# A hybrid attention layer on eight cores: other waits ahead of the second pair's keys, one gate unit moved, one SiLU moved

### What does this kernel compute?

```python
def layer(x, mem):                                   # x (1, 1024, 2048), mem (1, 256, 2048), float32
    h = rmsnorm(x, norm_pre_w)
    dq, dk, dv, gq, gk, gv, g_lr, mq, gate = split(h @ w_in)
    a = dilated_attention(dq * 64 ** -0.5, dk, dv, rel_bias)       # 12 heads of 64
    o_gla = gla_attention(gq, gk, gv, log_alpha(g_lr), gla_norm_w)
    o_mem = memory_attention(mq * 64 ** -0.5, rmsnorm(mem), w_mem_kv)   # 4 heads
    mix = concatenate([a, o_gla, o_mem])
    y = (mix * silu(gate)) @ w_out
    return x + rmsnorm(y, norm_post_w)
```

### Which lines change?

The last `dv2` unit has five `g3` units behind it in place of four, and the one before it two in place of three. Before the first key matmul of `dk1`, TensorE waits for the remainders out of bank 0 only (`v_lo` 5), and for those out of bank 1 (`v_lo` 6) before its first matmul into that bank; it no longer waits there for bank 2. ScalarE does the SiLU of `g3` after it has rounded the first dilated queries, in place of at the end of `g3`.

```diff
-    counts = iter((2, 2, 2, 3, 3, 4) + (3, 3, 3, 3, 4) + (3, 3, 4, 2, 2, 2) + (3, 3, 3, 3, 4))
+    counts = iter((2, 2, 2, 3, 3, 4) + (3, 3, 3, 3, 4) + (3, 3, 4, 2, 2, 2) + (3, 3, 3, 2, 5))
@@ ScalarE
                     if att_step(u, k):
                         attention(*att_step(u, k))
+                    if name == "dk1" and k == AT_Q:
+                        evac("g3")
...
-                if u + 1 == END[name] and name in SEC_NO and name[0] != "o":
+                if u + 1 == END[name] and name in SEC_NO and name[0] != "o" and name != "g3":
                     evac(name)
@@ TensorE
                 if name == "dk1":
 
-                    pe.wait_ge(v_lo, 6)
-                    pe.wait_ge(evac_dve, SEC_NO["dv2"] + 1)
+                    pe.wait_ge(v_lo, 5)
...
-                    return key_products(pieces, whi, wlo, first, final)
+                    return key_products(pieces, whi, wlo, first, final, 6 if name == "dk1" else 0)
...
-            def key_products(pieces, whi, wlo, first, final):
+            def key_products(pieces, whi, wlo, first, final, second=0):
...
-                    for out_, thi, tlo, opens, closes in pieces:
+                    for at, (out_, thi, tlo, opens, closes) in enumerate(pieces):
+                        if first and n == 0 and at == 1 and second:
+                            pe.wait_ge(v_lo, second)
                         mm = pe.matmul(out_, wt, (thi, tlo)[part], start=first and n == 0 and opens, stop=final and n == len(passes) - 1 and closes)
```

### What does the profiler show before the change?

The page is one execution under the profiler, slowest core; times in us unless marked ns, Lnnn a source line. Parts: engine busy times, 40 slices in busy tenths (PEclk is TensorE's granted clock), DMA queues, the critical chain, the costliest instruction groups (busy, mean ns, idle before and its releaser), DMA issues.

```text
span 679.5 us, 10556 instructions; the slowest of 8 cores (670.8 to 679.5 us)
## 1 busy us (share of the span) xinstructions
PE 641.9 (94%) x3874; PEld 570.8 (84%) x3874; DVE 275.6 (41%) x473; ACT 354.8 (52%) x675; POOL 390.4 (57%) x333
## 2 busy tenths in 40 slices
PE   4898999899989999999999999999989999999894
PEld 3687988688878888888899989999979999989672
DVE  3798635435662222222402322411224243342687
ACT  4788646536854444444543645546454343343574
POOL 1443335546746566666555566567775576666473
PEclk9999999999989999999999999999989999999898
DMA  7998347876525555555544445546546443455681
GB/s 216 303 288 274 86 107 158 192 195 169 165 71 166 168 172 173 171 166 174 171 141 145 153 154 170 171 123 197 170 130 178 127 124 101 139 147 191 187 262 62
DMA packets 65350, 113.18 MB, mean 167 GB/s; under 512 B 11687, under 2 KB 17895, under 8 KB 65300
## 3 DMA queue, kind: packets, MB, share of 16 engines
q1 hardware_dynamic: 62608, 106.51, 53.1%
q0 software_dynamic: 2000, 4.79, 2.4%
q10 hardware_dynamic: 692, 1.22, 0.6%
HBM read 111.39 MB, written 6.99 MB: 174 GB/s over the span
## 4 chain that ended last, share of the span: by engine, by line
PE 78%; DVE 6%; ACT 6%; DMA 5%; issue 3%; SPq 1%; POOL 0%; DVEq 0%; ACTq 0%
PE ps L1471 23%; PE ps L1424 5%; PE ps L1425 5%; PE ps L1426 5%; PE ps L1406 4%; PE ps L1382 4%; PE ps L1381 4%; PE ps L1380 4%; PE ps L1410 4%; PE ps L1407 4%; DMA xtb<-in_x_t 3%; ACT w_hi L699 2%; DMA w_raw<-in_w_units 2%; PE ps L1601 1%; PE ps L1592 1%
## 5 line engine op out<-in xcount | busy, mean ns | idle before, releaser
L625 POOL TENSOR_TENSOR w_lo<-w_raw,w_hi 128x512 fp32r<-128x512 f32 x237 | 313.3, 1343 | 210.1 <-ACT w_hi L699 208.5
L699 ACT ACTIVATE w_hi<-w_raw 128x512 fp32r<-128x512 f32 (+1 forms) x314 | 187.3, 623 | 157.3 <-PE ps L1426 49.0
L1471 PE MATMUL ps<-hTa_hi,w_hi 128*128 128x352 f32 (+1 forms) x352 | 94.4, 350 | 1.5 <-DVEq L1072 1.3
L1001 DVE TENSOR_TENSOR w_lo<-w_raw,w_hi 128x512 fp32r<-128x512 f32 x61 | 57.3, 943 | 85.5 <-ACT w_hi L699 85.4
L1471 PE MATMUL ps<-hTa_lo,w_hi 128*128 128x352 f32 (+1 forms) x352 | 89.2, 335 | 0.0
L1424 PE MATMUL ps<-w_hi,hTa_hi 128*128 128x256 f32 x288 | 81.7, 284 | 0.6 <-POOL w_lo L625 0.5
L1471 PE MATMUL ps<-hTa_hi,w_lo 128*128 128x352 f32 (+1 forms) x320 | 81.0, 335 | 0.0
L1425 PE MATMUL ps<-w_lo,hTa_hi 128*128 128x256 f32 x288 | 80.5, 280 | 0.0
L1426 PE MATMUL ps<-w_hi,hTa_lo 128*128 128x256 f32 x288 | 80.4, 279 | 0.0
L1471 PEld LDWEIGHTS ps<-hTa_hi,w_hi 128*128 128x128 f32 x352 | 58.9, 193 | 7.2 <-DVE vhl L1108 1.7
L1471 PEld LDWEIGHTS ps<-hTa_lo,w_hi 128*128 128x128 f32 x352 | 59.4, 192 | 0.0
(11 more groups left out here) (252 smaller groups left out, 1210.4 us busy)
## 6 DMA issues: line engine op xcount, KB each, us to landing
w_raw<-in_w_units SPq DMA_DIRECT2D x274, 256.0 KB, 3.3
w_raw<-in_x_units SPq DMA_DIRECT2D x32, 256.0 KB, 2.8
xta<-in_x_t SPq DMA_DIRECT2D x16, 384.0 KB, 7.2
bias_tables<-bias_rows SPq DMA_DIRECT2D x12, 320.0 KB, 7.0
over_v<-in_w_units SPq DMA_DIRECT2D x14, 256.0 KB, 4.0
w_raw<-in_w_units SPq DMA_DIRECT2D x16, 192.0 KB, 8.2
tab<-bias_tables POOLq DMA_DIRECT2D x12, 256.0 KB, 3.6
xtb<-in_x_t SPq DMA_DIRECT2D x16, 128.0 KB, 9.2
```

The costliest lines, as they stand in the source:

```text
L625: pool.tensor_tensor(low(u), raw(u), r32(w_hi[:, u % PARTS, :]), ALU.subtract).then_inc(lo_pool, 1)
L699: act.activation(dst[:, 0:n], src[:, 0:n], ACT.Copy).then_inc(hi_done, 1)
L1471: mm = pe.matmul(out_, wt, (thi, tlo)[part], start=first and n == 0 and opens, stop=final and n == len(passes) - 1 and closes)
```

### What were the times without the change?

| | before |
|---|---|
| time, median of 3 runs | 680.13 us (679.43 to 692.8) |
| the profiled execution's own time | 681.24 us |
| its span, slowest core (core 5) | 679.5 us (cores 670.8 to 679.5) |
| mean granted clock of the cores | 0.984 to 0.989 |
| TensorE busy | 641.9 us, 94% |
| ScalarE busy | 354.8 us, 52% |
| VectorE busy | 275.6 us, 41% |
| GpSimd busy | 390.4 us, 57% |
| chain that ended last: TensorE | 78% |

### Did it help?

The edit saved 0.61% of the run time.

| | before | changed |
|---|---|---|
| time, median of 5 runs each | 680.89 us (679.43 to 692.8) | 675.95 us (674.26 to 715.77) |
| ratio, 95% interval | | 0.9939, 0.9915 to 0.9963 |
| profiled execution's own time | 681.24 us | 677.11 us |
| its span, slowest core | 679.5 us (core 5) | 675.3 us (core 2) |

The ratio is some 4 us less, 2.5 to 5.8 by the interval: smaller than 2%, but clear of noise. The ratios, and the times of single runs further down, leave out slow runs, those over 1.5% above the fastest of the same kernel: here 715.77 us (one die at a granted clock of 0.885), 692.8 and 690.83 us.

A forecast was written before the change was run, and what follows sets the result against it. The prediction took TensorE to bound this stretch and summed -1.7 us (logits' wait), -1.4 us (clock) and +0.1 us (keys) to -3.0 us. It forecast 677.2 us, range 674.8 to 680.2.

The forecast's parts named there:

- The first wait: Before the second pair's first keys: the 1.3 us stop stays, keys begin 0.1 us later, with another releaser.
- The second wait: Before the first dilated logits: queries rounded at about 496.5, ahead of the logits' turn at 498.2; 1.7 us gone.
- The clock: TensorE from 500 to 504 us: mean granted clock 0.65 costs 1.4 us; most of this half-speed stretch goes.
- The sum: Whole kernel: -1.7 - 1.4 + 0.1 = -3.0 us, carried because TensorE is busy to the end; 677.2 us.
- The way to the slower side: After the keys: clock falls anyway, later table loads and keys' late remainder delay pair 0's exponentials; 682 us, chance unstated.

### Why was the prediction right, and where a size was off?

**The main cause.** The time fell because ScalarE rounds the first dilated queries before it does the last gate SiLU. Before, two table loads of 1.28 us, the SiLU of 0.69 us and one unit's rounding stood ahead of the queries' rounding on ScalarE; TensorE stood still for 1.7 us at the first logits, and behind that stop its clock fell to half on seven of eight cores, which cost 1.5 to 1.7 us more. The items between the first table load and the queries' rounding, in the kernel before:

```profile
496.57 0.69 ACT L798 ACTIVATE sg<-ps,small 128x512 f32<-128x512 f32 x1
...
497.28 1.28 ACT L799 ACT_TABLE_LOAD   x1
...
498.57 0.63 ACT L699 ACTIVATE w_hi<-w_raw 128x512 fp32r<-128x512 f32 x1
```

With the SiLU moved alone, nothing else touched, the kernel took 0.9945 of the time before (0.9919 to 0.9971), against 0.9939 (0.9915 to 0.9963) for the whole change, and the stretch from the first gate SiLU to the first dilated values went from 125.3 to 125.8 us (124.2 on the one core whose clock held) to 122.0 to 122.5, against 122.3 to 122.7 for the whole change.

**The first wait: right.** The prediction said that the keys would stop as long as before, 0.1 us longer, because one more gate unit pushes the rounding of their first weight unit behind the eviction of the last values. Measured 1.47 us against 1.27, released by GpSimd in place of VectorE; counted from the first gate SiLU the keys began 0.1 us later. (The prediction put the end of the old eviction at 493.56, where the next rounding starts; by its row it ends at 493.71. Nothing here hangs on it.) With that unit rounded ahead of the eviction the stop was 0.2 us; with the gate unit back in its place 0.66 us. So the two parts of the change meant for the keys undo each other: the waits bank by bank take off some 0.6 us, the moved unit puts 0.8 us on.

**The second wait: right.** The prediction had the queries rounded 1.7 us ahead of the turn of the logits. They were rounded at 495.38 us, and the logits began 1.4 us later, at 496.83, without a wait. Nor did the exponentials suffer: with the table back, ScalarE still waited for the logits' minimum, 0.3 us on this core and 0.6 to 0.7 on the others.

**The clock: right, its size off.** The prediction took 1.4 us for the fall, 0.35 of the 4 us in one row. The fall goes on past that row: over 500 to 508 us the mean was 0.79, which is 1.7 us.

```profile
500.00:508.00 8.00, 8.00 (x34) 6.70 (x33) 1.24 (x3) 3.39 (x6) 4.82 (x5) 0.79 0.34 66
```

This is the term of the sum that was mis-sized. By the time from the first gate SiLU to the first dilated values a fall was a little cheaper: before, the seven cores with one took 1.5 us longer (median) than the one without. All of it came back, since no core's clock fell in this stretch in the changed kernel. The reason given, one stop left in place of two, holds for stops of up to 1.5 us only: with the SiLU ahead of the queries and the keys' stop cut to 0.2 us, the one stop of 2.6 us at the logits brought the clock down on seven of eight cores. And how much the clock gives back depends on how many cores it falls on, which no run here lets one forecast: with the SiLU left in its old place and the rest of the change made, stops of 1.5 and 1.3 us brought it down on three of eight cores, where before 1.3 and 1.7 us did so on seven. The Trainium skill, "TensorE: Matmul & The Clock Gate", section "What's actually happening", says that the gate follows how busy the array has been recently and knows two states, 1.2 and 2.4 GHz. By that rule two stops close to each other make a fall likelier. The rows agree as far as they go: 0.50 is the lower of the two levels, and in this stretch it came only behind a late start of the logits, though not on every core with the same stops.

**The sum.** Forecast 3.0 us, 677.2; the rows give 1.7 + 1.7 - 0.2 = 3.2 us, and the stretch from the first gate SiLU to the first dilated values moved by 3.1 (125.7 to 122.6, the medians of the eight cores). The median moved from 680.89 to 675.95 us. What lies between these 3 us and the ratio's 4.2 is within its interval of 2.5 to 5.8, and the traces show nothing of the change in it: the cores reached the first gate SiLU between 381.6 and 387.9 us before and between 379.7 and 386.7 after, in a part of the kernel that is the same in both. The way to the slower side, that the clock falls all the same and the later table loads push the exponentials back, did not happen.

**What the reading before left out.** The two stops were read as two costs that can be won one by one. They are not. While the SiLU stood ahead of the queries, the start of the logits was fixed by ScalarE, and whatever the keys saved was waited for there: the two stops were 1.3 + 1.7 us before, 0.7 + 2.3 with the waits bank by bank alone, 1.5 + 1.3 with waits and unit, 0.2 + 2.6 with the keys' unit rounded early as well. Only with the SiLU moved does a shorter stop of the keys show: from the first gate SiLU to the first dilated values 122.3 to 122.7 us became 121.0 to 121.6.

**What stays open.** Whether the shorter stops of the keys are worth anything in the whole time: the changed kernel with the gate unit in its old place took 0.9938 of the time before, with two units rounded ahead of the eviction 0.9931, and these cannot be told from 0.9939. Behind the first dilated values the cores of all eight kernels needed another 163.1 to 168.3 us, least where the clock did not fall some 120 us further on and most where it fell there for twice as long as usual (6.8 us in place of 3.4); that spread hides a gain of 0.9 or 1.1 us. Nor was it tried whether the clock falls behind a stop of the logits shorter than 1.3 us, or whether the keys' stop has a share in the fall: no kernel had a stop of 1.3 to 1.7 us at the logits and none at the keys.

### What carries over to other kernels?

Where one engine serves two consumers in a fixed order, look for the slow item with slack that stands ahead of the quick one without: the SiLU here was done 4.8 us before anything used it (497.26 against 502.03 us), and the queries behind it were waited for. Two waits one after the other may be one: follow each back to its releaser, and if the second's does not depend on the first stop's end, a gain in the first is lost in the second. And when a unit of work is moved in a pipelined order, check on which side of an eviction its neighbours' preparation comes to lie.

### What did the runs show of the hardware?

A stop of TensorE of 1.3 to 2.6 us at the logits, 2.8 to 3.0 us in all with the one before it, brought the granted clock to 0.50 in 23 of 32 core records: 7 of 8 before, 3 of 8, 7 of 8 and 6 of 8 in the three changed kernels that kept the SiLU ahead of the queries. The four kernels with the SiLU behind the queries had one stop of 0.2 to 1.5 us in this stretch, and no fall in 32 records. Each fall cost about 1.7 us (one minus the granted clock, summed over stretches of one microsecond), and one core had two of them, 3.4 us. In three of those four kernels a core with one fall took 1.2 to 1.9 us longer from the first gate SiLU to the first dilated values than a core of the same execution without (in the fourth, the cores without had other waits as well). So one execution has cores with and without the fall, at the same stops.

A change of the activation table cost 1.28 us and nothing visible beside it: the load began at 495.65, the SiLU at 496.95, the load back at 497.65. The Trainium skill, "ScalarE: Activation LUTs", section "What ACT_TABLE_LOAD costs", gives about 1283 ns for the load, as measured here, and about 1380 ns more for a drain, 2.66 us for every switch to another set. No such drain shows in these rows, and here the measurement decides: load, SiLU and load back took 3.3 us from start to end, where the page's figures would give an estimate of 5.3 us for the two switches alone.
